# Gate columns in plain fp32 column tiles, earlier square sums, and a reordered low half in a transformer layer

### What does this kernel compute?

```python
def rms_norm(x, gain):
    xf = x.astype(jnp.float32)
    y = xf * lax.rsqrt(jnp.mean(xf * xf, axis=-1, keepdims=True) + NORM_EPS)
    return (y * gain.astype(jnp.float32)).astype(x.dtype)
...
        u = rms_norm(h, norm_mix[l])
        p = u @ w_in[l]
        fq, fk, fv, ff, gqkv, gz, ga, gb, mq = jnp.split(p, SPLITS, axis=-1)
...
        log_f = jax.nn.log_sigmoid(ff.astype(jnp.float32) + fox_f_bias[l].astype(jnp.float32))
...
    beta = jax.nn.sigmoid(bt.astype(jnp.float32))
    g = -jnp.exp(a_log.astype(jnp.float32)) * jax.nn.softplus(a.astype(jnp.float32) + dt_bias.astype(jnp.float32))
...
        mkv = rms_norm(mem, mem_norm[l]) @ w_mem_kv[l]
...
        h = h + mix @ w_out[l]

        gate, up = jnp.split(rms_norm(h, norm_ffn[l]) @ w_gate_up[l], 2, axis=-1)
        h = h + (jax.nn.silu(gate) * up) @ w_down[l]
```

### What does the change do?

The gate columns are multiplied by the input's gain on GpSimd once and stay plain fp32; TensorE multiplies them with the raw input in sixteen plain fp32 matmuls, one for each row block, which go in turn to four column tiles of one bank. ScalarE copies three of the four partial sums out, and VectorE adds all four. The split of the gate columns by ScalarE and VectorE and the clearing of their tile go away. The squares are summed behind visit 13 instead of 15, the sums over partitions and all gate matmuls stand behind visit 14. ScalarE's copy of the column sums waits for the gate matmuls too. At visit 29 VectorE makes a weight block's low half ahead of the memory root instead of behind it.

```diff
@@ -309,8 +309,7 @@
         out_raw = place("out_raw", 4 * SLOT, F32, m_at)
         own_raw = place("own_raw", 2 * SLOT, F32, m_at + 20 * 1024)
 
-        wg = place("wg", KD * 64, F32R, m_at + 16 * 1024)[:, :].rearrange("p (k c) -> p k c", k=KD)
-        WG_LO = 32
+        wg = place("wg", KD * NG, F32, m_at + 16 * 1024)[:, :].rearrange("p (k c) -> p k c", k=KD)
 
         k_sq_hi = place("k_sq_hi", SEQ, F32R, m_at + 16 * 1024)
         k_sq_lo = place("k_sq_lo", SEQ, F32R, m_at + 18 * 1024)
@@ -781,12 +780,11 @@
 
             def gates(ks):
 
-                pe.wait_ge(sem("gate_w_split"), 1)
+                pe.wait_ge(sem("pool_set"), 1)
                 pe.wait_ge(sem("input_split"), KD)
                 for k in ks:
-                    w = wg[:, k, 0:WG_LO + NG]
-                    mm(bank[3][0:WG_LO + NG, :], w, x_hi[:, k, :], start=(k == 0), stop=False)
-                    last = mm(bank[3][0:WG_LO + NG, :], w, x_lo[:, k, :], start=False, stop=(k == KD - 1))
+                    rows_ = slice(32 * (k % 4), 32 * (k % 4) + NG)
+                    last = mm(bank[3][rows_, :], wg[:, k, :], x_raw[:, k, :], start=(k < 4), stop=(k >= KD - 4))
                 if ks[-1] == KD - 1:
                     last.then_inc(sem("gates_ready"), 1)
 
@@ -1114,12 +1112,12 @@
                 for w in range(N_OUT2):
                     if OUT2_AT[w] == t:
                         out2_unit(w)
-                if t == VPG - 1:
+                if t == VPG - 3:
                     pe.wait_ge(sem("raw_squared"), UPG)
                     squares_by_quarter(x_parts, x_sq, SEQ)
-                    gates(range(6))
+                if t == VPG - 2:
                     input_sums()
-                    gates(range(6, KD))
+                    gates(range(KD))
                 if t == MEM_SUMS_AT:
                     pe.wait_ge(sem("raw_squared"), UPG + 4)
                     squares_by_quarter(mem_parts, mem_sq, MEM_LEN)
@@ -1221,10 +1219,12 @@
             def x_square(j):
                 fn(x_sq[j], res_t[:, 1024 * j:1024 * j + 1024], ACT.Square).then_inc(sem("raw_squared"), 1)
 
-            def input_roots():
-
+            def input_parts():
                 act.wait_ge(sem("raw_sums"), 1)
                 fn(x_root, x_parts, ACT.Copy).then_inc(sem("raw_parts"), 1)
+
+            def input_roots():
+
                 act.wait_ge(sem("raw_sums"), 2)
                 act.wait_ge(sem("ident_in"), 16)
                 link(fn(own_root, x_col_sums, ACT.Ln, scale=1.0 / (32 * D_MODEL), bias=eps))
@@ -1256,6 +1256,7 @@
 
                     act.wait_ge(sem("own_turned"), g)
                 act.wait_ge(sem("norm_ready"), 1)
+                act.wait_ge(sem("gates_ready"), 1)
                 col = 0 if OWN_COLS[g][0] == "gq" else 1
                 fn(own_tok, bank[0][:, 0:OWN_W], ACT.Copy, scale=own_root[:, col:col + 1]).then_inc(sem("own_copied"), 1)
 
@@ -1454,11 +1455,9 @@
                 g, at_end = divmod(t, VPG)
                 if at_end == 0 and 0 < g <= N_OWN:
                     own_take(g - 1)
-                if t == 4:
-                    act.wait_ge(sem("pool_set"), 1)
-                    act.wait_ge(sem("par_in"), 32)
-                    fn(wg[:, :, 0:NG], gate_w, ACT.Copy).then_inc(sem("gate_w_hi"), 1)
-                if t == VPG - 1:
+                if t == VPG - 3:
+                    input_parts()
+                if t == VPG - 2:
                     input_roots()
                 if t == MEM_SUMS_AT:
                     memory_parts()
@@ -1467,7 +1466,9 @@
                 if t == VPG:
 
                     act.wait_ge(sem("gates_ready"), 1)
-                    fn(gz, bank[3][WG_LO:WG_LO + NG, :], ACT.Copy).then_inc(sem("gates_low"), 1)
+                    for tile_, dst in ((1, gz), (2, gl), (3, rows)):
+                        last = fn(dst, bank[3][32 * tile_:32 * tile_ + NG, :], ACT.Copy)
+                    last.then_inc(sem("gates_low"), 1)
                 if t == VPG + 1:
                     gate_exps()
                 if t == VPG:
@@ -1789,6 +1790,8 @@
 
                 dve.wait_ge(sem("gates_low"), 1)
                 link(tt(gz, bank[3][0:NG, :], gz, ALU.add))
+                link(tt(gl, gl, rows, ALU.add))
+                link(tt(gz, gz, gl, ALU.add))
                 link(tt(gz, gz, x_root[0:NG], ALU.mult))
                 link(ts(gz, gz, A["gate_bias"][0:NG], A["gate_sign"][0:NG], ALU.add, ALU.mult))
                 stt(gl, gz, -1.0, gz, ALU.mult, ALU.max).then_inc(sem("gate_abs"), 1)
@@ -1832,8 +1835,6 @@
                 u, half = divmod(t, 2)
                 if half == 0 and u + AHEAD < UPG:
                     x_split(u + AHEAD)
-                if t == MEM_ROOT_AT:
-                    memory_root()
                 if VPG < t < END_VISIT0 and t % VPG == VPG - 1:
                     take_k(t // VPG, *GROUPS[t // VPG])
                 if 0 < t <= END_VISIT0 and t % VPG == 0:
@@ -1842,6 +1843,8 @@
                     lo_half(PROJ_UNITS + t - END_VISIT0 + AHEAD)
                 elif half == 1:
                     lo_half(u + AHEAD)
+                if t == MEM_ROOT_AT:
+                    memory_root()
                 for n in range(len(PASSES)):
                     if t == ADDED_AT[n] + 1:
                         pass_add(n)
@@ -1851,10 +1854,6 @@
                 if t == VPG - 1:
                     input_root()
                     take_k(0, *GROUPS[0])
-                if t == 5:
-                    dve.wait_ge(sem("gate_w_hi"), 1)
-                    tt(wg[:, :, WG_LO:WG_LO + NG], gate_w, wg[:, :, 0:NG].bitcast(F32), ALU.subtract) \
-                        .then_inc(sem("gate_w_split"), 1)
                 if t == VPG:
                     gates_abs()
                 if t == VPG + 1:
@@ -1945,14 +1944,15 @@
                     pool.wait_ge(sem("y_ready"), N_LEVELS * p + 1)
                     couple(p, 5)
 
-            nc.gpsimd.memset(wg.rearrange("p k c -> p (k c)").bitcast(F32), 0.0).then_inc(sem("pool_set"), 1)
             for j in range(UPG):
                 for k in (2 * j, 2 * j + 1):
 
                     pool.wait_ge(sem("input_split"), k + 1)
                     copy(x_own[:, k, 0:OWN], x_hi[:, k, OWN0:].bitcast(F32))
                     copy(x_own[:, k, OWN:P], x_lo[:, k, OWN0:].bitcast(F32)).then_inc(sem("x_own_ready"), 1)
-            pool.wait_ge(sem("par_in"), 16)
+
+            pool.wait_ge(sem("par_in"), 32)
+            tt(wg, gate_w, A["norm_mix"].unsqueeze(2).to_broadcast([P, KD, NG]), ALU.mult).then_inc(sem("pool_set"), 1)
             pool.wait_ge(sem("const_in"), 16)
             pool.wait_ge(sem("ident_in"), 16)
             copy(ones_r[:, :], K["ones"]).then_inc(sem("pool_set"), 1)
```

### What does the profiler show before the change?

One profiled execution on the slowest core, in us unless ns is written; L12 is line 12 of the kernel. 1 busy time (PEld: TensorE's weight loads), 2 busy tenths in 40 slices (PEclk: granted clock), 3 DMA queues, 4 the chain that ended last, 5 costly groups with the idle time before them and its releaser, 6 DMA issues.

```text
span 883.5 us, 11236 instructions; the slowest of 8 cores (880.5 to 883.5 us)
## 1 busy us (share of the span) xinstructions
PE 746.9 (85%) x4651; PEld 463.4 (52%) x4651; DVE 309.7 (35%) x573; ACT 256.1 (29%) x424; POOL 42.5 (5%) x68
## 2 busy tenths in 40 slices
PE   5999899999999999999999979999666666666665
PEld 4767788987777877556788443333111111111111
DVE  4666877648654595336545220000000000000000
ACT  6756466635343453322353111000000000000000
POOL 3400000001000011000001000000000000000000
PEclk9999999999999999999999969999999999999999
DMA  8934578776333442668899999999999999999996
GB/s 268 328 104 143 156 234 233 233 223 201 113 118 129 154 124 69 174 212 260 291 340 339 319 320 309 339 340 336 323 336 341 344 328 340 345 337 333 338 327 217
DMA packets 42387, 227.88 MB, mean 258 GB/s; under 512 B 5675, under 2 KB 6059, under 8 KB 22881
## 3 DMA queue, kind: packets, MB, share of 16 engines
q1 hardware_dynamic: 38912, 222.84, 77.2%
q10 hardware_dynamic: 3425, 4.33, 2.0%
HBM read 226.59 MB, written 0.56 MB: 257 GB/s over the span
## 4 chain that ended last, share of the span: by engine, by line
PE 55%; DMA 32%; DVE 8%; ACT 2%; issue 2%; SPq 0%; ACTq 0%; DVEq 0%
PE psum L753 12%; PE psum L740 10%; PE psum L741 8%; PE psum L742 8%; DMA tokens<-in_w_down 8%; DMA big_raw<-in_w_gate_up 8%; DMA w_raw<-in_w_gate_up 4%; DMA rows_raw<-in_w_down 4%; DMA work<-in_w_gate_up 4%; DMA big_raw<-in_w_down 3%; DMA tokens<-in_x_t 2%; PE psum L905 1%; DVE w_lo L1535 1%; PE psum L758 1%; PE psum L759 1%
## 5 line engine op out<-in xcount | busy, mean ns | idle before, releaser
L740 PE MATMUL psum<-x_hl,w_hi 128*128 128x512 f32 x288 | 122.2, 424 | 14.8 <-DVE x_hl L1541 10.0
L1197 ACT ACTIVATE w_hi<-w_raw 128x1024 fp32r<-128x1024 f32 (+1 forms) x104 | 102.6, 988 | 73.0 <-PE psum L759 32.8
L1535 DVE TENSOR_TENSOR w_lo<-w_raw,w_hi 128x1024 fp32r<-128x1024 f32 x88 | 107.0, 1220 | 44.7 <-ACT w_hi L1197 43.7
L1893 DVE TENSOR_TENSOR work<-psum,work 128x256 f32<-128x256 f32 x11 | 4.7, 425 | 318.0 <-ACT work L1515 318.0
L741 PE MATMUL psum<-x_hl,w_hi 128*128 128x512 f32 x288 | 114.3, 397 | 0.0
L753 PE MATMUL psum<-big_raw,work 128*64 128x512 f32 x360 | 85.8, 600 | 32.0 <-DMA big_raw<-in_w_gate_up 16.9
L742 PE MATMUL psum<-x_hl,w_lo 128*128 128x512 f32 x224 | 88.3, 394 | 0.0
L1510 ACT ACTIVATE work<-psum,small 128x512 f32<-128x512 f32 x11 | 7.6, 687 | 262.3 <-PE psum L753 262.3
L740 PEld LDWEIGHTS psum<-x_hl,w_hi 128*128 128x128 f32 x288 | 54.9, 190 | 32.9 <-issue 19.1
L753 PEld LDWEIGHTS psum<-big_raw,work 128*64 128x64 f32 x360 | 23.9, 136 | 88.6 <-issue 65.6
L741 PEld LDWEIGHTS psum<-x_hl,w_hi 128*128 128x128 f32 x288 | 55.2, 192 | 8.1
(11 more groups left out here) (331 smaller groups left out, 1107.6 us busy)
## 6 DMA issues: line engine op xcount, KB each, us to landing
w_raw<-in_w_proj SPq DMA_DIRECT2D x96, 512.0 KB, 4.7
big_raw<-in_w_gate_up SPq DMA_DIRECT2D x28, 1024.0 KB, 33.6
big_raw<-in_w_down SPq DMA_DIRECT2D x17, 1024.0 KB, 34.5
tokens<-in_w_gate_up SPq DMA_DIRECT2D x16, 1024.0 KB, 32.9
out_raw<-in_w_gate_up SPq DMA_DIRECT2D x11, 1024.0 KB, 34.6
split_raw<-in_w_gate_up SPq DMA_DIRECT2D x10, 1024.0 KB, 33.0
w_raw<-in_w_gate_up SPq DMA_DIRECT2D x6, 1024.0 KB, 37.1
own_raw<-in_w_gate_up SPq DMA_DIRECT2D x6, 1024.0 KB, 33.0
```

What stands on the lines that cost most here:

```text
L740: mm(dst, ahi, bhi, start=first, stop=False)
L1197: fn(split_slots(u)[0], split_raw_unit(u), ACT.Copy).then_inc(hi_done, 1)
L1535: tt(lo, split_raw_unit(u), hi.bitcast(F32), ALU.subtract).then_inc(lo_done, 1)
L1893: tt(act_prod[:, c % 2], turned[:, :, 1, :], silu_gate, ALU.mult).then_inc(sem("act_mult"), 1)
```

### How fast was the old version?

| what | value |
|---|---|
| time, median of 2 runs | 885.87 us |
| the profiled execution: its time, its span on the slowest core | 885.33 us, 883.5 us |
| TensorE busy in the span | 746.9 us (85%) |
| VectorE, ScalarE busy | 309.7 us (35%), 256.1 us (29%) |
| squares of the input (L766) | 32 records from 39.61 to 43.2 us |
| gate matmuls (L788, L789) | 32 records in 43.18 to 51.98 us, 6 row blocks ahead of the sums and 10 behind |
| sums (L773 and L775) | 45.95 to 47.29 us |
| DMA share in 400 to 440, 440 to 480, 480 to 883 us | 0.91, 1.00, 0.98 |

### What was predicted before the run?

It took TensorE's waits for the root chain and for VectorE's low halves as the bound. Gains of 2.1 + 1.2 = 3.3 us, less some tenths, gave 885.9 - 3.0 = 882.9 us, 880.9 to 885.2 in 8 cases of 10.

### Did it help?

Run time stayed within half a per cent, down by 0.41%.

The changed kernel takes 882.08 us (median of 13 runs) where the kernel before took 886.41 us (12 runs in the same comparison). The ratio is 0.9959 with a 95% interval of 0.9947 to 0.9970: 3.6 us less, between 2.7 and 4.7. Medians are over all executions, ratios over the fast ones alone, those in which no die ran long at a lower clock. The profiled execution took 882.08 us, its slowest core spans 880.3 us.

A forecast was written before the change was run, and what follows sets the result against it.

The forecast's parts named there:

- Sixteen gate matmuls in four column tiles cost what the squares cost, 3.6 us.: First column group, TensorE: sixteen gate matmuls in the squares' form take 3.6 us, where 32 take about 7.4.
- The way to slower: Gate matmuls: 18-column tiles do not overlap, sixteen take 13.8 us, kernel ends near 891 us; no chance of its own.
- The root chain hides, and the second group starts 4.5 us sooner.: End of first column group: root chain ends at 47.8 under the last visit; second group starts at 48.1, not 52.66.
- Two more copies and two more additions take 2.5 us of it back, as two waits at low halves, the first of 1.8 us.: Low halves at 58.24 and 65.41: ScalarE copies and VectorE additions add 2.5 us in front, leaving 2.1 us of gain.
- The low half in front of the memory root gives 1.2 us.: Memory root at 88.63 us: low half done earlier, while VectorE idles, makes the read ending TensorE's wait 1.2 us sooner.
- Behind 92 us the chain shifts as one, and the weight stream starts with it.: After 92 us: the whole chain shifts together, and the second half's weight stream starts sooner with it.
- Less some tenths for new idle time of TensorE.: Deduction from the summed gain of 3.3 us: some tenths lost to new TensorE idle time, giving 3.0 us.

### Why was the prediction right, and where it was not?

The prediction was 882.9 us, 3.0 us less than before, and 882.08 us was measured, with a ratio of 0.9959 (2.7 to 4.7 us less).

**The main cause.** The second column group starts 4.55 us sooner, because the chain from the sums of squares to the first group's bank read (roots on ScalarE, refinement on VectorE, 5.3 us) now runs while TensorE still has the gates and a visit of the projection to do. 2.68 us of that are given back at once, behind the longer gate arithmetic, and another 1.0 us a core on average by half clock behind the longer waits, which leaves 0.9. The other part of the gain is VectorE's low half of a weight block, made in front of the memory root: 1.13 us, and 0.8 us of half clock spared. That is 2.8 us in all, and 3.6 (2.7 to 4.7) was measured at the end. The 4.55 us need two parts at once. With the squares early and the old gates (32 matmuls, 7.4 us) the group starts 0.91 us sooner; with the short gates (3.6 us), but squares, sums and gates in their old place behind visit 15, 0.97 us sooner, as TensorE then stands 2.68 us waiting for the roots; with both 4.55. At the end, the kernel with the short gates in the old place was no faster than before (882.79 against 882.38 us, ratio 1.0005), the early squares alone took 885.41 against 886.25 us (0.9997), and the low half in front of the memory root alone 884.33 against 886.25 (0.9985, 0.9973 to 0.9996).

**Step by step.**
- *Sixteen gate matmuls in four column tiles cost what the squares cost, 3.6 us.* Right: 3.56 us from the first to the next matmul (43.25 to 46.81), with 18 columns as with 32. The way to slower, that tiles of 18 columns don't overlap, did not happen. The Trainium skill, on its page "TensorEngine Tiling (Array Packing)", section "Tiling Modes", says that different tiles can load weights and multiply in parallel; the trace agrees, as sixteen matmuls of full width would have taken 13.8 us at the 0.86 us that the one of the sums takes.
- *The root chain hides, and the second group starts 4.5 us sooner.* Right: 4.55, with the chain's last read done 0.24 us ahead of the second group's start.
- *Two more copies and two more additions take 2.5 us of it back, as two waits at low halves, the first of 1.8 us.* Right: 2.68 us (two copies take 1.20 us, two additions 1.43 us), in waits of 1.8 to 1.9 us. With those four operations left out, the time from ScalarE's read of the first group's own columns, 2 us into the second group, to the sum over the memory's squares fell back from 33.75 to 31.1 us, where it was 31.07 before, and the kernel took 876.21 us against 882.38 for the kernel before, a ratio of 0.9931 in place of 0.9959. The same page of the Trainium skill, in "PSUM Bottleneck", says that tiling speeds up TensorE but not the emptying of its banks; here that is these 2.68 us, against 3.64 won by the shorter gates.
- *The low half in front of the memory root gives 1.2 us.* Right: 1.13 us on every core of every kernel that has it.
- *Behind 92 us the chain shifts as one, and the weight stream starts with it.* Right in substance. From VectorE's last low half (475.14 us before, 471.87 after, on core 6) to the end it is 407.6 us before and 407.4 us after, medians over the cores, so what is won ahead of it arrives. The stretches between 113 and 399 us are the same in all the profiles too (225.5 and 60.8 us, medians).
- *Less some tenths for new idle time of TensorE.* This is the term that was mis-sized, and it hides two terms of opposite sign. Behind the two longer waits TensorE fell to half clock on six of the eight cores, and on four of them that cost 1.55 us on the path; over the three profiled kernels that have both waits it is 1.0 us a core on average. Against it, the shorter wait at the memory group (1.17 us for 2.3) spares a half clock that cost 0.9 us a core before, worth 0.8. The net of the two, 0.2, came out near the tenths I had taken off, but by two effects several times as large that I had not priced.
- The prediction took the parts as one sum and did not ask what the new gate form brings by itself. In this kernel it brings nothing that the runs can tell from zero: 3.64 us at the start of the second group, less 2.68 for the gate arithmetic, less 1.0 for the clock. The kernel with the old 32 gate matmuls and the other two parts has the ratio 0.9958, the whole change 0.9959; each is known to 0.0012, so the two differ by less than about 1.5 us.

**What stays open.** The sum of the stretches is 2.8 us and the end says 3.6 (2.7 to 4.7). Whether the rest is noise was not settled. Nor was another gap: the low half in front and the early squares gained 1.3 and 0.3 us apart, and 3.7 us (2.6 to 4.8) together, where the stretches give 2.8 either way. The two comparisons ran on different chips. Times of different chips can't be set beside each other: the kernel before took 882.38 us on one and 886.25 on the other, and in the profiles the time from the last low half to the end was 403.1 to 405.7 us in the four taken on the first, 407.4 and 408.0 in the two on the second (medians over the cores).

The change also takes the split of the gate columns out of the first group (0.53 us on VectorE at 26 us before); from the first matmul to the end of visit 13 it is 25.9 us before and 25.7 after, means over cores that spread by 0.4 to 0.6 us, so a gain there of some tenths is neither shown nor excluded. One piece of the single pair of profiles is chance: at about 400 us every kernel waits 2.23 us, and the half clock behind it, 1.2 us, struck six cores of the profile before and two of the profile after, and 31 of 64 over all eight traces.

### What carries over to other kernels?

When a chain on other engines ends a wait of TensorE, start it earlier only with enough matmuls behind it to cover it, and shorten those matmuls only if the chain is covered: here each alone brought 0.9 us at that wait and both 4.55. Column tiles make TensorE's part short and hand the adding of the partial sums to ScalarE and VectorE; count that on the engine where it queues, since 3.64 us won on TensorE cost 2.68 there, and the half clock behind the longer waits took the rest. Measure parts of a microsecond as distances between marks on each core; away from half clock they repeated within 0.1 us on nearly all cores, where the ends of some ten runs left one microsecond or more open on either side.

### What did the runs show of the hardware that had not been expected?

- A wait of the same length is followed by half clock on some cores and not on others. Behind 2.23 us of waiting at 400 us it came on 31 of 64 cores; behind 2.3 us at the memory group on 16 of 24, and behind 1.17 us at the same place on 4 of 40. It was granted 0.5 of full speed (1.2 of 2.4 GHz), and it cost 0.6 to 2.4 us where TensorE was on the path.
- It costs nothing where another wait lies behind it: on two cores of the changed kernel it began at 57.5 and 59.0 us, ahead of the wait at 64 us, and the stretch was 33.75 us as on the cores without it.
- A column tile of 18 columns costs the same as one of 32: 3.56 us for sixteen matmuls of plain fp32 with 512 columns moving, against 3.57 for the squares.
